# Eight taps and the bias of the last block of a depthwise convolution summed by GpSimd

### What is the reference?

```python
def conv_branch(a, hist, w_dw, b_dw, ln_w, ln_b, w_o):
    full = jnp.concatenate([hist.astype(a.dtype), a], axis=1)
    y = lax.conv_general_dilated(full, w_dw[:, None, :], window_strides=(1,), padding='VALID',
                                 dimension_numbers=('NWC', 'WIO', 'NWC'),
                                 feature_group_count=D_CONV) + b_dw
    y = jax.nn.silu(layernorm(y, ln_w, ln_b))
    return y @ w_o, full[:, -CONV_STATE:]
```

### What was edited?

GpSimd gets eight of the 31 taps of the last block. After the weight pieces of chunk k, and before those of chunk mq, it forms bias plus taps 1 to 8 in the space of the finished blocks 0 and 1 of the convolution's input: one multiply-add with two scalars, then seven pairs of a multiply and an addition. VectorE's first tap of the block, before a tensor_scalar with the bias, becomes a scalar_tensor_tensor that waits for that sum and adds it; the 22 taps that are left follow.

```diff
+POOL_TAPS, POOL_TAPS_AFTER = 8, 6
...
+        pool_sum, pool_part = aT[:, 0, 0:CONV_OUT], aT[:, 1, 0:CONV_OUT]
+        s_ptap = p.sem("conv_tap_by_pool")
...
+                def last_taps():
+
+                    j = CT - 1
+                    pool.wait_ge(s_a, S0 + len(SPANS) * CT)
+                    pool.wait_ge(s_y, S0 + 2)
+                    pool.wait_ge(s_eturn, S0 + 1)
+                    for k in range(1, POOL_TAPS + 1):
+                        if k == 1:
+                            ins = pool.tensor_scalar(pool_sum, aT[:, j, k:k + CONV_OUT], taps[:, j, k:k + 1], c.vec[:, V_BDW + j:V_BDW + j + 1], ALU.mult, ALU.add)
+                        else:
+                            pool.wait_ge(s_ptap, S0 + 2 * k - 3)
+                            pool.tensor_scalar(pool_part, aT[:, j, k:k + CONV_OUT], taps[:, j, k:k + 1], None, ALU.mult).then_inc(s_ptap, 1)
+                            pool.wait_ge(s_ptap, S0 + 2 * k - 2)
+                            ins = pool.tensor_tensor(pool_sum, pool_part, pool_sum, ALU.add)
+                        ins.then_inc(s_ptap, 1)
...
+                    if ci == POOL_TAPS_AFTER:
+                        last_taps()
...
                 def tap(n):
                     j, k = n // CW, n % CW
+                    if j == CT - 1 and k:
+                        k += POOL_TAPS
...
-                        ins = dve.tensor_scalar(yj, a[:, 0:CONV_OUT], taps[:, j, 0:1], c.vec[:, V_BDW + j:V_BDW + j + 1], ALU.mult, ALU.add)
+                        if j == CT - 1:
+                            dve.wait_ge(s_ptap, S0 + 2 * POOL_TAPS - 1)
+                            ins = dve.scalar_tensor_tensor(yj, a[:, 0:CONV_OUT], taps[:, j, 0:1], pool_sum, ALU.mult, ALU.add)
+                        else:
+                            ins = dve.tensor_scalar(yj, a[:, 0:CONV_OUT], taps[:, j, 0:1], c.vec[:, V_BDW + j:V_BDW + j + 1], ALU.mult, ALU.add)
...
                 def taps_until(n):
-                    for k in range(t.taken, min(n, CT * CW)):
+                    for k in range(t.taken, min(n, CT * CW - POOL_TAPS)):
                         tap(k)
...
-                taps_until(CT * CW)
+                taps_until(CT * CW - POOL_TAPS)
```

### What did one profiled run look like?

The page is one execution under the profiler, slowest core; times in us unless marked ns, Lnnn a source line. Parts: engine busy times, 40 slices in busy tenths (PEclk is TensorE's granted clock), DMA queues, the critical chain, the costliest instruction groups (busy, mean ns, idle before and its releaser), DMA issues.

```text
span 4125.9 us, 34754 instructions
## 1 busy us (share of the span) xinstructions
PE 3325.8 (81%) x9650; PEld 1672.7 (41%) x9650; DVE 2727.9 (66%) x6256; ACT 1079.0 (26%) x2508; POOL 2392.3 (58%) x2340
## 2 busy tenths in 40 slices
PE   8899799899999687687777777777777778687777
PEld 7787454543435233233333333333333333233332
DVE  4599562577879666666665666666666666666674
ACT  5222672223422121222121212212121222212221
POOL 5221241265556566666666666666666666666665
PEclk9999899899999799899989898999999999899999
DMA  6324646699899999999999999999999999999998
GB/s 211 94 79 131 173 114 223 249 326 349 324 374 343 369 393 371 361 362 368 366 377 365 362 372 376 366 367 378 370 359 371 372 369 361 362 371 370 361 358 321
DMA packets 439389, 1329.13 MB, mean 322 GB/s; under 512 B 68170, under 2 KB 104166, under 8 KB 439199
## 3 DMA queue, kind: packets, MB, share of 16 engines
q0 software_dynamic: 313344, 1140.99, 73.2%
q1 hardware_dynamic: 116426, 164.54, 12.4%
q10 hardware_dynamic: 9429, 21.38, 1.4%
HBM read 1283.17 MB, written 43.55 MB: 322 GB/s over the span
## 4 chain that ended last, share of the span: by engine, by line
PE 30%; POOL 17%; issue 13%; DMA 12%; another core or an unknown queue 7%; DVE 3%; ACT 2%; ACTq 1%; SPq 0%; DVEq 0%; POOLq 0%
PE open_sums_ps L2437 13%; POOL late_u_rows L2310 9%; POOL late_v_rows L2320 8%; PE open_sums_ps L1753 7%; DMA late_v_rows<-in_peer_v,late_expert_idx 6%; PE open_h_T_ps L1767 4%; DMA late_u_rows<-in_peer_u,late_expert_idx 3%; PE open_q_and_scores_ps L2364 2%; DVE late_u_rows L2667 1%; DMA open_weight_columns<-in_w_in 1%; PE open_sums_ps L1693 1%; PE open_h_T_ps L2342 1%; PE open_q_and_scores_ps L1724 1%; ACTq L1959 1%
## 5 line engine op out<-in xcount | busy, mean ns | idle before, releaser
L2437 PE MATMUL open_sums_ps<-late_v_rows,late_diag 128*128 128x512 f32 (+1 forms) x3336 | 1704.1, 648 | 503.0 <-DMA late_v_rows<-in_peer_v,late_expert_idx 236.8
L2667 DVE CUSTOM_DVE_ANT_0 late_u_rows<-late_u_rows,open_rows_ps 128x1024 f32<-128x1024 f32 x944 | 1148.6, 1217 | 713.1 <-DMA late_u_rows<-in_peer_u,late_expert_idx 572.2
L2437 PEld LDWEIGHTS open_sums_ps<-late_v_rows,late_diag 128*128 128x128 f32 (+1 forms) x3336 | 634.6, 201 | 1453.5 <-issue 1368.5
L2320 POOL DMA_INDIRECT late_v_rows<-in_peer_v,late_expert_idx x880 | 846.9, 962 | 563.4 <-remote 234.4
L2310 POOL DMA_INDIRECT late_u_rows<-in_peer_u,late_expert_idx x880 | 865.3, 983 | 284.0 <-issue 254.0
L2483 ACT ACTIVATE late_diag<-identity,late_weights 128x128 f32<-128x128 f32 x770 | 266.2, 391 | 790.4 <-remote 391.1
L1666 POOL DMA_INDIRECT open_u_rows<-in_peer_u,late_expert_idx x112 | 155.6, 1389 | 269.1 <-DVE late_dots L2099 130.0
L2489 ACT ACTIVATE late_gelu<-late_dots 128x4 f32<-128x4 f32 x236 | 48.1, 204 | 983.4 <-issue 701.2
L483 POOL TENSOR_TENSOR front_w_lower<-front_w_raw,front_w_upper 128x512 fp32r<-128x512 f32 x62 | 94.5, 1543 | 194.7 <-ACT front_w_upper L689 193.6
L1139 POOL TENSOR_SCALAR attn_probs<-attn_probs,attn_row_scale 128x256 f32<-128x256 f32 (+2 forms) x68 | 93.0, 1374 | 195.8 <-DVE attn_row_scale L1250 195.7
L868 DVE SCALAR_TENSOR_TENSOR front_x_and_conv_y<-front_conv_input_T,front_conv_taps,front_x_and_conv_y 128x1118 f32<-128x1118 f32 x120 | 170.7, 1422 | 2.1
(11 more groups left out here) (397 smaller groups left out, 4635.7 us busy)
## 6 DMA issues: line engine op xcount, KB each, us to landing
open_weight_columns<-in_w_in SPq DMA_DIRECT2D x64, 256.0 KB, 6.3
late_u_rows<-in_peer_u,late_expert_idx POOLq DMA_INDIRECT x880
late_v_rows<-in_peer_v,late_expert_idx POOLq DMA_INDIRECT x880
front_w_raw<-in_w_in SPq DMA_DIRECT2D x48, 256.0 KB, 5.5
scr_m<-open_gated SPq DMA_DIRECT2D x42, 256.0 KB
open_weight_columns<-in_peer_w_q SPq DMA_DIRECT2D x32, 256.0 KB, 13.4
open_weight_columns<-in_w_in ACTq DMA_DIRECT2D x32, 256.0 KB, 23.0
w_mem_o<-scr_m SPq DMA_DIRECT2D x14, 512.0 KB
```

What stands on the lines that cost most here:

```text
L2320: pool.indirect_dma_start(v[m % V_RING][:], None, io["peer_v"][0], bass.IndirectOffsetOnAxis(ap=rows_of(m), axis=0)).then_inc(s_v[m % V_RI ...
L2437: ins = pe.matmul(acc[0:rows, h, :], diag[k % DIAGS][:, 0:rows], v[n % V_RING][:, h * BANK:(h + 1) * BANK], start=(at == (0 if t else AHEA ...
L2667: dve.tensor_tensor_reduce(u[n % U_RING][:], u[n % U_RING][:], h2_rows, 1.0, 0.0, ALU.mult, ALU.add, dots[:, n % COLS:n % COLS + 1]).then_ ...
```

### How fast was the old version?

| what | value |
|---|---|
| time, median of 3 runs | 4126.44 us (4116.57, 4126.44, 4129.6) |
| the profiled execution: its time, its span | 4127.85 us, 4125.9 us |
| busy over the span: PE, DVE, ACT, POOL | 81%, 66%, 26%, 58% |
| mean granted TensorE clock | 0.924 of full speed |
| all 120 of the taps at L868 | 170.7 us on DVE, median 1.38 us |
| first matmul of chunk mq | starts at 351.97 us |
| PE clock granted at 415 to 425, 425 to 435, 435 to 445 us | 0.50, 0.51, 0.83 |
| DMA share, GB/s at 405 to 415, 415 to 425 us | 0.29, 82 and 0.14, 57 |

### Did it help?

Change in run time: +0.42%.

The change made the kernel slower. It takes 4136.04 us (median of 15 runs, 4125.5 to 4149.82) against 4121.36 us before (median of 15 runs on the same chips, 4113.09 to 4129.6); the ratio is 1.0042, with a 95% interval of 1.0028 to 1.0055.

What follows compares the result with a forecast made beforehand. VectorE's last eight taps were taken to bound the front's end, then SyncE's queue: 8.5 us back, less 1.5 for late weight pieces, leaves 7, so 4126.4 - 7 = 4119.4 us; range 4111 to 4127 us.

Steps and rivals of the forecast that it cites:

- VectorE's last eight taps set the end of the front: End of front: taps run 408.78 to 420.08 us; without them SyncE's queue limits at 411.5, returning 8.5 of 11.3 us.
- What the change adds is off the path if GpSimd is in time: Before the last block: GpSimd, free at 296.2 us, ends its sum near 345 to 347; VectorE wants it at 356.9.
- The first tap of the block grows by 0.5 us: VectorE's first tap of the last block grows by about 0.5 us, inside a stretch that has that slack.
- The mq weight pieces come in a burst: Chunk mq: pieces come after 346 us, end at 358 or 363; TensorE slips 1 to 5 us, 1.5 taken off.
- The strongest way to the slower side: VectorE's taps slow GpSimd by half, sum near 371 us, TensorE slips up to 20: about 4138 us; slower side 0.05.
- The shift is kept after the front: From the attention on: same work starts earlier, the 7 us are kept, no clock is won; TensorE still idles some 8 us.

### Why was the prediction wrong?

The forecast was 4119.4 us, 7 us less than before. The kernel took 4136.04 us, 0.42% more than before, outside the range that ended at 4127 us, and on the side that had a chance of 0.05.

The main cause: while a GpSimd instruction reads SBUF, a VectorE instruction with two tensors from SBUF waits for it, and most of VectorE's work at the end of the front is of that kind: the taps of the convolution take 74.3 of its 113.5 busy us from 296 us on. Beside GpSimd's fifteen instructions a tap took 3347 ns in place of 1376. From 296 us to the end of the front VectorE's 46 taps took 1922 ns each in place of 1376, and eight products of k rows with their gain 1139 in place of 692: 25.1 + 3.6 = 28.7 us lost, to save eight taps of 1.41 us, 11.3 us. Of the 28.7, 26.5 were lost by 350 us, beside the fifteen, and the rest beside the weight pieces that followed them in a burst. Where GpSimd did the same fifteen instructions and VectorE still did all its taps, the attention started 23.1 us later than before and the kernel was 0.62% slower; where nobody did the eight taps, 8.3 us earlier, and 0.35% faster.

Step by step:

- **VectorE's last eight taps set the end of the front, and without them SyncE's queue does, with its stores of the last chunk's (mq) rows, 8.5 us earlier.** Right. With the taps left out and nothing in their place the block's store was issued at 411.58 us (forecast: 411.6), and the attention started 8.3 us earlier.
- **What the change adds is off the path if GpSimd is in time.** This is the step that failed. GpSimd was in time: I had put the end of its sum at 345 to 347 us, it came at 348.8, 8 us before the 356.9 at which VectorE wanted it in the kernel before, and 35 us before the delayed VectorE came to it. But its being in time says nothing of what its instructions do to VectorE while they run. The forecast put GpSimd's effect on VectorE at nothing, without a reason, and so kept a tap at 1.38 us throughout; beside GpSimd it took 3.35 us, and 28.7 us were lost that the sum did not have.
- **The first tap of the block grows by 0.5 us.** Right: 1.37 us in place of 0.85.
- **The mq weight pieces come in a burst and put TensorE back by 1 to 5 us; I took 1.5.** Not what happened in the change. TensorE was already late by its waits for rows (15.3 us for k rows in place of 2.6), ScalarE's halves of the pieces came later with it, and after the first five pieces GpSimd was waiting for ScalarE again (up to 5.3 us). With the eight taps left out and only the pieces made late, the attention started 6.3 us later than without the delay (0.9 us of it from before the burst), so the term was too small for a kernel where it does occur. Two things were not in it: TensorE's granted clock fell to 0.66 of full speed from 360 to 365 us, after 5 us in which it was busy for 2.3, and the burst holds up VectorE as well (four taps at 1904 ns).
- **The strongest way to the slower side.** It gave 4138 us, near the 4136 measured, but by another way: I had GpSimd slowed by half and its sum coming at 371 us, after VectorE wanted it. In the trace GpSimd's seven multiplies took 3.44 to 4.09 us where 3.1 was estimated, its additions 2.71 to 3.38 where 3.3 was, and its first instruction 1.28 where 3.1 was; the sum was never waited for. The one who lost was VectorE, and that the two sums lie 2 us apart is chance.
- **The shift is kept after the front.** On the whole yes. The attention started 13.9 us later and the median is 14.7 us higher; with GpSimd's work only added 23.1 us later and 24.9 us higher; with the fifteen instructions on one partition 15.0 us later and 9.6 us higher; without the eight taps 8.3 us earlier and 14.2 us lower; with the weight pieces made late besides 2.0 us earlier and 4.9 us lower; with memsets in place of GpSimd's arithmetic 7.9 us earlier and 6.5 us lower; with four taps moved 1.0 us earlier and 0.3 us higher. Each difference of medians is uncertain by some 4 to 9 us.

How 28.7 us of loss and 11.3 us of gain became 13.9: VectorE's busy time from 296 us to its end grew by 17.6 us (113.50 to 131.11); its idle time in that stretch shrank from 10.5 to 3.9, which took 6.6 of it; so it ended 11.0 us later (420.1 to 431.1). The mq stores, which trail the last rows, then held the block's store back until 433.8, which is 2.7 us more; the remaining 0.2 us lie between that store and the attention.

The warning stood in the trace before. In the burst of eight weight pieces at 231.63 us, which I read only for GpSimd's price of 2.1 us a piece, VectorE's four taps took 9.37 us. The timeline of VectorE in the kernel before:

```profile
238.07 9.37 DVE L868 SCALAR_TENSOR_TENSOR front_x_and_conv_y<-front_conv_input_T,front_conv_taps,front_x_and_conv_y 128x1118 f32<-128x1118 f32 x4
```

That is 2.34 us a tap against the median of 1.38, 1 us lost on each. The kernel before has 22 taps between 296 and 350 us, the stretch that GpSimd's work was estimated to fill; at 1 us each that is an estimate of 22 us lost where 8.5 were to be gained, and the forecast would have been slower.

The same trace also shows why this was easy to miss. The eight pieces of the last chunk came one by one between 306 and 351 us, and the taps there kept their 1376 ns. Each piece but the first starts some 0.35 us before the end of a tap and then runs beside VectorE's work on the rows, most of which takes one of its tensors from PSUM; the first starts as a tap ends. The timelines of GpSimd and VectorE in the kernel before:

```profile
312.29 1.51 POOL L483 TENSOR_TENSOR front_w_lower<-front_w_raw,front_w_upper 128x512 fp32r<-128x512 f32 x1 [4.12 <-ACT front_w_upper L689]
...
311.27 1.37 DVE L868 SCALAR_TENSOR_TENSOR front_x_and_conv_y<-front_conv_input_T,front_conv_taps,front_x_and_conv_y 128x1118 f32<-128x1118 f32 x1
312.57 0.75 DVE L808 SCALAR_TENSOR_TENSOR front_cached_rows<-front_turned_ps,front_gain_T_q,front_turned 128x512 f32<-128x512 f32 x1
```

So it is GpSimd's work without pauses that has to be looked at, and not its single pieces.

The Trainium skill states the rule behind the main cause on its page "SBUF — State Buffer", in the section "Who interferes with whom": a VectorE instruction with two SBUF inputs contends with a GpSimd instruction that reads SBUF, not with one that only writes it. The same page of the Trainium skill has it in "Summary: rules for kernel authors" that the second of the two to issue is fully blocked until the first finishes. The traces agree: 3347 ns a tap beside multiplies and additions, each row of taps ending 0.98 to 1.19 us after one of them, and 1376 ns beside memsets.

### What carries over to other kernels?

Before work is moved from VectorE to GpSimd, look in the trace for a place where both already run, GpSimd without a pause, and compare the mean of one VectorE instruction there with its median elsewhere: here 2.34 against 1.38 us. Each GpSimd instruction that reads SBUF cost VectorE 1.7 to 1.9 us in this kernel (11.7 us with seven of them, 28.7 with fifteen, the weight pieces behind them counted in), while a tap moved saved 1.41 us and needed two such instructions. So the move costs VectorE more than it saves where VectorE's own work has two SBUF sources: with eight taps the kernel was 0.42% slower, and with four, where VectorE's idle time could take up the difference, it was as fast as before. Nothing was lost in these runs beside VectorE's reductions of one tensor or its work with one tensor from PSUM, nor beside GpSimd's memsets. Whether a move pays in such a place was not tried.

### What did the runs show of the hardware?

- The time that VectorE loses doesn't depend on the amount of data: fifteen instructions on one partition cost VectorE as much as on 128 (40.1 and 40.2 us for twelve taps), and GpSimd's own times did not change either (3.36 and 3.37 us for an addition).
- A VectorE tensor_scalar of one tensor and two scalars, 859 ns for 1118 columns elsewhere, took 1862 ns beside GpSimd's weight pieces: having one tensor source was not enough to escape, as it was for the tensor_reduce (673 ns). The Trainium skill, on the page "SBUF — State Buffer", section "Who interferes with whom", counts tensor_scalar among the operations that can enter a 2-port mode, in which they contend with GpSimd, and says that tensor_reduce never contends on trn2; both rows agree.
- GpSimd's first instruction, a multiply and an addition with two scalars over 1118 columns, took 1.28 us in the trace and the next began 1.38 us after it; the multiply alone took 3.44 to 4.09 us. What makes the single multiply slower is not shown by any run.
